# One GpSimd instruction of 512 columns in place of two of 256 for the low part of a feed-forward weight operand

## The chip, the cores and the metric

The kernel runs on one core of one Trainium2 chip. Five engines work side by side on that core, each with its own instruction stream, and tell each other by semaphores when a step is done: TensorE (PE) multiplies matrices, VectorE (DVE), ScalarE (ACT) and GpSimd (POOL) work element by element on 128 partitions, SyncE (SP) starts the DMA transfers. The metric is the device time in microseconds (us), less is better.

## The reference, cut to what matters

The reference is one step of a two-layer decoder trunk in fp32 on 512 prompt tokens and 64 sample tokens (576 columns in all). Each layer is a mixer and a SwiGLU feed-forward block; the change is in the feed-forward block alone:

```python
D_FF = ((-(-8 * D_MODEL // 3) + 255) // 256) * 256      # 2816 for D_MODEL = 1024
for i in range(DEPTH):                                   # DEPTH = 2
    ...
    h = rmsnorm(x, w['norm_ffn'][i])
    f = (jax.nn.silu(h @ w['ffn_w_gate'][i]) * (h @ w['ffn_w_up'][i])) @ w['ffn_w_down'][i]
    x = x + f.astype(x.dtype)
```

## The kernel before, in words

Every fp32 product is made of three faster ones. An operand is split into a high part (a rounded copy) and a low part (what the rounding lost), and `high*high + high*low + low*high` is added up in PSUM. For a weight operand ACT writes the high part (`operand_hi`, L784, tile `ring_hi`), and then GpSimd or VectorE writes the low part by a subtraction (`operand_lo`, tile `ring_lo`): GpSimd on L797 in pieces of 256 columns, VectorE on L792 in one instruction of 512. Both tiles are rings of seven slots, so ACT may begin an operand only when the one seven places earlier has been multiplied.

The feed-forward block of a layer takes its 22 column tiles (of 128 columns each) of gate and up in this way: two tiles plainly, and twenty in ten rounds of two, by a scheme with seven products in place of eight for a 2x2 block matrix. A round has 14 operands of 128x512, seven for gate (g) and seven for up (u). In the order in which they are split and multiplied they are P1g, P3u of the round before, P7g, P4u of the round before, P6g, P2g, P5g, P1u, P3g, P7u, P4g, P6u, P2u, P5u. P1, P2, P4 and half of the raw weights come straight from the DMA buffer `raw`; P7, P5, P6 and P3 are the sums S3, S1, S2 and S4, which VectorE makes of two raw blocks each (`sums`, L1188, in the order S1, S3, S2, S4; S3 overwrites a raw block, the other three go to `w_sum`). Of the 14 low parts VectorE makes P3g, P4g, P5u and P4u (`BY_VECTOR`), GpSimd the other ten. The rounds come in chunks of 3, 4 and 3; after each chunk the block's down product is added for that chunk (16 operands of 128x512, in the last chunk 128x384, GpSimd's in pieces of 256 and 128). A round that is not the first of its chunk is called a later round: seven in each layer.

No planner sets the order: each engine's instructions stand in the order in which the code issues them. In a later round VectorE's order is: the four sums of up, the low part of P3g, `h1` and `h2` (L1257, L1263: up times the activated gate, for the round before), the low part of P4g, two hidden low parts (`hidden_low`, L1167), the low part of P5u, `fg1` (L1240: it reads P3g's result from PSUM), the four sums of gate for the next round, `fg2` (L1245), the low part of P4u. The raw buffer has four slots; the transfer of the next weights into a slot is started by SP when the low parts of the operands in it are made (`given_back`), the fourth slot's (up) after the low part of P4u. On ACT stands, behind the high part of `h1` (L1043), the high parts of P7u and P4g and then the copy `f_s` (L1078), for which TensorE waits before it multiplies P5g.

Before the block lies a normalisation whose squares GpSimd adds up (`add_square`, L694, tile `n_ss`); GpSimd makes two plain operands' low parts ahead of its last addition, while VectorE writes the low parts of the normalised input (`late_low`, L670).

Of the kernel before, what the change touches and what calls it, by code (L numbers as in the profile page):

```python
# [7 lines left out]
F32 = mybir.dt.float32  # L8
F32R = mybir.dt.float32r
ALU = mybir.AluOpType  # L10
# [4 lines left out]
P = 128  # L15
# [297 lines left out]
def build(nc, x_prompt, x_sample, state_conv_a, state_conv_qkv, state_delta, state_ret, norm_mix, norm_ffn,  # L313
# [6 lines left out]
    with ctx:  # L320
        def sb(stack, name, shape, dt=F32):
            return stack.enter_context(nc.sbuf_tensor(name, [P] + shape, dt))

        def sem(name):
            return ctx.enter_context(nc.semaphore(name))
# [6 lines left out]
        ring_hi = sb(ctx, "ring_hi", [RING, KT * P // 2], F32R)  # L332
        ring_lo = sb(ctx, "ring_lo", [RING, KT * P // 2], F32R)
# [119 lines left out]
        f_low = [sem("ffn_w_lo_gpsimd"), sem("ffn_w_lo_vector")]  # L453
# [292 lines left out]
        def operand(layer, op):  # L746

            key = feed.ops[op]
            if key[0] == "plain":
                return raw[:, PLAIN_RAW[layer][key[1]], key[2] * 512:(key[2] + 1) * 512]  # L750
            if key[0] == "round":
                b = "gu".index(key[2][2])
                return {"1": raw[:, 2 * b, 0:512], "2": raw[:, 2 * b, 512:1024], "4": raw[:, 2 * b + 1, 512:1024],
                        "7": raw[:, 2 * b + 1, 0:512], "5": w_sum[:, b, 0, :], "6": w_sum[:, b, 1, :],
                        "3": w_sum[:, b, 2, :]}[key[2][1]]
            n = WIDTHS[key[1]] * P // 2
            return raw[:, key[2] % 4, key[3] * n:(key[3] + 1) * n]
# [28 lines left out]
        def operand_lo(eng, layer, op):  # L786

            src, r = operand(layer, op), feed.slot(layer, op)
            n = src.shape[1]
            eng.wait_ge(f_hi, feed.n(layer, op) + 1)  # L790
            if feed.on_vector[op]:
                nc.vector.tensor_tensor(ring_lo[:, r, 0:n], src, ring_hi[:, r, 0:n].bitcast(F32), ALU.subtract)\  # L792
                    .then_inc(f_low[1], 1)
                return
            for a in range(0, n, 2 * P):
                piece = slice(a, min(a + 2 * P, n))
                ins = nc.gpsimd.tensor_tensor(ring_lo[:, r, piece], src[:, piece], ring_hi[:, r, piece].bitcast(F32),  # L797
                                              ALU.subtract)
            ins.then_inc(f_low[0], 1)

        def operand_low(eng, layer, op):

# [310 lines left out]
        def ffn_gpsimd(pool, layer):  # L1113
            k = 2 * layer + 1

            def own(first, last):
                for op in range(first, last):
                    if not feed.on_vector[op]:
                        operand_lo(pool, layer, op)
# [30 lines left out]
        def ffn_vector(dve, layer):  # L1150
# [73 lines left out]
            def low_of(q, name):  # L1224
                operand_lo(dve, layer, feed.at["round", q, name])
# [50 lines left out]
            for q in range(feed.rounds):  # L1276
# [23 lines left out]
                if c == last:  # L1300
                    operand_lo(dve, layer, feed.down(c, 0, 1))
# [1223 lines left out]
```

## Time and profile before

| what | value |
|---|---|
| median of 3 runs | 1863.39 us (1854.48 to 1870.08) |
| the profiled execution's own time | 1870.2 us |
| its span, first to last instruction | 1868.4 us |
| busy: PE, DVE, ACT, POOL | 95%, 54%, 41%, 53% of the span |
| mean granted TensorE clock | 0.968 of full speed |

The span is what the views of the trace cover; 1.8 us of the execution's own time lie around it. The feed-forward block of the first layer lies from about 466 to 886 us of the span, that of the second from about 1424 to 1844 us. A busy PE is not one at its peak, since its matmuls overlap.

### The profile page before, as it was taken

What the parts mean: (1) busy time and instruction counts of PE and PEld (TensorE: products, weight loads), DVE (VectorE), ACT (ScalarE), POOL (GpSimd) and SP (SyncE); (2) the same over time, 40 slices, a digit from 0 to 9 for tenths busy, and PEclk for the clock granted to TensorE, in tenths of its full rate; (3) what the DMA queues carried; (4) which work ended last, traced back from release to release, by engine and by line L of the source; (5) the groups of instructions that cost most, each with busy time, mean ns of one, the idle gap of its engine ahead of it and who ended that gap; (6) DMA issues with size and microseconds to landing.
All of it is one profiled execution on the core that took longest, in us unless ns stands there. A gap on an engine that the chain in (4) does not pass through costs nothing.

```text
span 1868.4 us, 33278 instructions
## 1 busy us (share of the span) xinstructions
PE 1767.1 (95%) x12827; PEld 1705.4 (91%) x12827; DVE 1014.0 (54%) x1395; ACT 764.5 (41%) x1218; POOL 981.1 (53%) x1135
## 2 busy tenths in 40 slices
PE   8999999998899999999999999999997899999997
PEld 6898998987799999999999999999996899999996
DVE  3445454455674574575453455355355764664664
ACT  4626243343543353344333243323326452552441
POOL 3544435354786676574443353344335875775652
PEclk8899998998999999999999999999998999999998
DMA  5112121211123223122341442344142232233221
GB/s 153 46 35 80 45 69 45 70 56 47 56 81 113 69 82 111 57 82 77 109 119 56 119 119 85 89 120 119 56 120 87 68 101 81 73 95 94 79 80 51
DMA packets 254342, 154.03 MB, mean 82 GB/s; under 512 B 5136, under 2 KB 246549, under 8 KB 254240
## 3 DMA queue, kind: packets, MB, share of 16 engines
q1 hardware_dynamic: 239888, 140.25, 26.3%
q10 hardware_dynamic: 14352, 12.39, 2.0%
q8 instruction: 68, 1.11, 0.2%
q14 instruction: 34, 0.28, 0.0%
HBM read 138.26 MB, written 14.36 MB: 82 GB/s over the span
## 4 chain that ended last, share of the span: by engine, by line
PE 38%; issue 17%; POOL 11%; DVE 8%; ACT 3%; DMA 2%; ACTq 0%; POOLq 0%; DVEq 0%; SPq 0%
PE acc L561 19%; PE acc L904 13%; POOL ring_lo L553 9%; PE mx L904 4%; DVE w_sum L1188 3%; DMA raw<-in_ffn_w_up 1%; PE mx L2191 1%; DVE raw L1188 1%; POOL n_ss L694 1%; ACT ring_hi L784 1%; PE mx L1554 1%; DVE h_raw L1257 0%; POOL ring_lo L797 0%; DVE t_lo L1163 0%; DVE yT L715 0%
## 5 line engine op out<-in xcount | busy, mean ns | idle before, releaser
L553 POOL TENSOR_TENSOR ring_lo<-raw,ring_hi 128x256 fp32r<-128x256 f32 x404 | 314.4, 810 | 515.1 <-ACT ring_hi L545 515.1
L797 POOL TENSOR_TENSOR ring_lo<-raw,ring_hi 128x256 fp32r<-128x256 f32 (+1 forms) x432 | 377.3, 898 | 204.6 <-ACT ring_hi L784 203.9
L561 PE MATMUL acc<-xn_hi,ring_hi 128*128 128x288 f32 x1328 | 310.7, 316 | 14.6 <-POOL ring_lo L553 7.5
L561 PE MATMUL acc<-xn_hi,ring_lo 128*128 128x288 f32 x1328 | 290.1, 301 | 0.0
L561 PE MATMUL acc<-xn_lo,ring_hi 128*128 128x288 f32 x1328 | 289.1, 300 | 0.0
L561 PEld LDWEIGHTS acc<-xn_hi,ring_hi 128*128 128x128 f32 x1328 | 217.1, 193 | 30.4 <-issue 17.5
L784 ACT ACTIVATE ring_hi<-raw 128x512 fp32r<-128x512 f32 (+1 forms) x272 | 163.3, 612 | 174.5 <-PE acc L561 125.6
L561 PEld LDWEIGHTS acc<-xn_hi,ring_lo 128*128 128x128 f32 x1328 | 219.1, 193 | 0.0
L561 PEld LDWEIGHTS acc<-xn_lo,ring_hi 128*128 128x128 f32 x1328 | 218.2, 193 | 0.0
L545 ACT ACTIVATE ring_hi<-raw 128x1024 fp32r<-128x1024 f32 x101 | 106.3, 1055 | 164.0 <-PE acc L561 163.4
L797 POOL TENSOR_TENSOR ring_lo<-w_sum,ring_hi 128x256 fp32r<-128x256 f32 x160 | 153.6, 981 | 35.9 <-ACT ring_hi L784 35.9
L561 PE MATMUL acc<-h_hi,ring_lo 128*128 128x288 f32 x704 | 151.4, 296 | 0.0
L561 PE MATMUL acc<-h_lo,ring_hi 128*128 128x288 f32 x704 | 151.3, 296 | 0.0
L561 PE MATMUL acc<-h_hi,ring_hi 128*128 128x288 f32 x704 | 151.3, 296 | 0.0
L904 PE MATMUL acc<-xn_hi,ring_hi 128*128 128x288 f32 x480 | 143.4, 299 | 7.2 <-DVE f_g L1210 7.2
L904 PE MATMUL acc<-xn_lo,ring_hi 128*128 128x288 f32 x480 | 142.9, 298 | 0.0
L904 PE MATMUL acc<-xn_hi,ring_lo 128*128 128x288 f32 x480 | 142.7, 297 | 0.0
L904 PE MATMUL acc<-t_hi,ring_hi 128*128 128x288 f32 x320 | 97.2, 304 | 23.4 <-ACT f_s L1078 19.7
L561 PEld LDWEIGHTS acc<-h_hi,ring_hi 128*128 128x128 f32 x704 | 113.0, 188 | 0.0
L561 PEld LDWEIGHTS acc<-h_hi,ring_lo 128*128 128x128 f32 x704 | 112.9, 188 | 0.0
L561 PEld LDWEIGHTS acc<-h_lo,ring_hi 128*128 128x128 f32 x704 | 112.8, 188 | 0.0
L904 PEld LDWEIGHTS acc<-xn_hi,ring_hi 128*128 128x128 f32 x480 | 91.6, 191 | 7.7 <-DVE f_g L1210 7.7
(382 smaller groups left out, 3858.0 us busy)
## 6 DMA issues: line engine op xcount, KB each, us to landing
raw<-in_odd_w_in SPq DMA_DIRECT2D x48, 512.0 KB, 3.9
raw<-in_ffn_w_gate SPq DMA_DIRECT2D x44, 512.0 KB, 3.8
raw<-in_ffn_w_up SPq DMA_DIRECT2D x44, 512.0 KB, 3.8
raw<-in_ffn_w_down SPq DMA_DIRECT2D x32, 512.0 KB, 4.0
raw<-in_even_w_in SPq DMA_DIRECT2D x29, 512.0 KB, 4.1
r_s<-in_state_ret SPq DMA_DIRECT2D x8, 1024.0 KB, 5.6
raw<-in_odd_w_out SPq DMA_DIRECT2D x16, 512.0 KB, 3.8
out<-r_s ACTq DMA_DIRECT2D x8, 1024.0 KB, 4.5
```

The lines of the kernel that those rows point to most:

```text
L545: nc.scalar.activation(w_hi[:, d, 0:n * P], raw[:, s, 0:n * P], ACT.Copy).then_inc(hi_ready, 1)
L553: ins = nc.gpsimd.tensor_tensor(w_lo[:, d, piece], raw[:, s, piece], w_hi[:, d, piece].bitcast(F32), ALU.subtract)
L561: ins = nc.tensor.matmul(out, w, mv[:, tokens], start=first and n == 0, stop=last and n == 2)
L694: nc.gpsimd.tensor_tensor(n_ss[:, :], n_ss[:, :], n_sq[:, t % 2, :], ALU.add).then_inc(q_ss, 1)
L784: nc.scalar.activation(ring_hi[:, feed.slot(layer, op), 0:src.shape[1]], src, ACT.Copy).then_inc(f_hi, 1)
L797: ins = nc.gpsimd.tensor_tensor(ring_lo[:, r, piece], src[:, piece], ring_hi[:, r, piece].bitcast(F32), ALU.subtract)
L904: ins = nc.tensor.matmul(out, w, mv[:, j, :], start=start and j == 0 and n == 0, stop=stop and j == KT // 2 - 1 and n == 2, skip_group_che ...
L1188: s_sum.done(nc.vector.tensor_tensor(out, one, other, op), name + "gu"[b])
L1554: return nc.tensor.matmul(out, lhs, rhs, start=start, stop=stop)
L2191: return nc.tensor.matmul(out, lhs, rhs, start=start, stop=stop)
```

## The change: one piece for the whole operand

GpSimd's loop over pieces of 256 columns becomes one instruction over all columns of the operand (512, and 384 in the last chunk's down product). The increment of the semaphore `f_low[0]`, which before hung on the last piece, hangs on the one instruction. VectorE's branch, the other engines, and the split of the mixers' weights (`split_lo`, L553, pieces of 256) stay as they are. Behind the change all lines carry numbers lower by three.

```diff
                 nc.vector.tensor_tensor(ring_lo[:, r, 0:n], src, ring_hi[:, r, 0:n].bitcast(F32), ALU.subtract)\
                     .then_inc(f_low[1], 1)
                 return
-            for a in range(0, n, 2 * P):
-                piece = slice(a, min(a + 2 * P, n))
-                ins = nc.gpsimd.tensor_tensor(ring_lo[:, r, piece], src[:, piece], ring_hi[:, r, piece].bitcast(F32),
-                                              ALU.subtract)
-            ins.then_inc(f_low[0], 1)
+            nc.gpsimd.tensor_tensor(ring_lo[:, r, 0:n], src, ring_hi[:, r, 0:n].bitcast(F32), ALU.subtract)\
+                .then_inc(f_low[0], 1)
```

## Rows read from the trace of the kernel before

**Rows 1.** Groups of GpSimd's instructions by line and form, whole span.
```profile
line engine op names shapes xcount | busy us, mean ns | idle before us <-releasers
L797 POOL TENSOR_TENSOR ring_lo<-raw,ring_hi 128x256 fp32r<-128x256 f32 x416 | 367.1, 907 | 204.6 <-ACT ring_hi L784 203.9
...
L2431 POOL TENSOR_TENSOR bm<-dm,ce 128x512 f32<-128x512 f32 x28 | 35.7, 1281 | 6.4 <-PE mx L2191 6.4
```

**Rows 2.** TensorE's waits in the rounds of layer one, 510 to 870 us.
```profile
PE acc L904 <- ACT f_s L1078: 10.9, 7, 2.0
```

**Rows 3.** TensorE's waits in the rounds of layer two, 1470 to 1845 us.
```profile
PE acc L904 <- ACT f_s L1078: 8.8, 7, 1.8
```

**Rows 4.** The chain that ended last, 628 to 730 us: start, length, what.
```profile
680.54 0.76 DVE h_raw L1257
...
683.01 0.40 ACT f_s L1078
...
683.46 5.04 PE acc L904 x36
```

**Rows 5.** VectorE in order of time, one later round, 657 to 683.5 us.
```profile
start us, us, engine line op out<-in xcount [idle before <-releaser]
...
659.13 0.73 DVE L792 TENSOR_TENSOR ring_lo<-raw,ring_hi 128x512 fp32r<-128x512 f32 x1 [0.63 <-ACT ring_hi L784]
659.79 2.50 DVE L1167 TENSOR_TENSOR h_lo<-h_raw,h_hi 128x576 fp32r<-128x576 f32 x2
...
662.82 0.69 DVE L792 TENSOR_TENSOR ring_lo<-w_sum,ring_hi 128x512 fp32r<-128x512 f32 x1
664.48 0.76 DVE L1240 TENSOR_TENSOR f_g<-acc,n_rs 128x576 f32<-128x576 f32 x1 [0.97 <-PE acc L904]
665.27 0.79 DVE L1188 TENSOR_TENSOR w_sum<-raw 128x512 f32<-128x512 f32 x1
...
668.39 1.11 DVE L1188 TENSOR_TENSOR w_sum<-raw,w_sum 128x512 f32<-128x512 f32 x1
...
670.83 0.69 DVE L792 TENSOR_TENSOR ring_lo<-raw,ring_hi 128x512 fp32r<-128x512 f32 x1
...
675.65 1.23 DVE L1188 TENSOR_TENSOR w_sum<-raw 128x512 f32<-128x512 f32 x1 [2.24 <-DMA raw<-in_ffn_w_up]
...
679.93 0.69 DVE L792 TENSOR_TENSOR ring_lo<-w_sum,ring_hi 128x512 fp32r<-128x512 f32 x1
```

**Rows 6.** GpSimd in order of time, the same round.
```profile
658.59 1.87 POOL L797 TENSOR_TENSOR ring_lo<-raw,ring_hi 128x256 fp32r<-128x256 f32 x2 [5.49 <-ACT ring_hi L784]
...
666.62 2.33 POOL L797 TENSOR_TENSOR ring_lo<-w_sum,ring_hi 128x256 fp32r<-128x256 f32 x2
...
672.11 1.44 POOL L797 TENSOR_TENSOR ring_lo<-w_sum,ring_hi 128x256 fp32r<-128x256 f32 x2 [1.31 <-ACT ring_hi L784]
673.51 1.44 POOL L797 TENSOR_TENSOR ring_lo<-raw,ring_hi 128x256 fp32r<-128x256 f32 x2
```

**Rows 7.** ScalarE in order of time, 664 to 673 us of the same round.
```profile
664.56 0.63 ACT L784 ACTIVATE ring_hi<-w_sum 128x512 fp32r<-128x512 f32 x1 [0.76 <-PE acc L904]
...
667.25 1.17 ACT L784 ACTIVATE ring_hi<-raw 128x512 fp32r<-128x512 f32 x2 [0.46 <-DVE raw L1188]
```

**Rows 8.** VectorE in order of time ahead of layer one's first round, 497 to 506 us.
```profile
496.58 0.69 DVE L1188 TENSOR_TENSOR w_sum<-w_sum,raw 128x512 f32<-128x512 f32 x1
497.31 1.25 DVE L1188 TENSOR_TENSOR w_sum<-raw,w_sum 128x512 f32<-128x512 f32 x1
```

**Rows 9.** GpSimd in order of time, the same stretch.
```profile
497.29 1.86 POOL L797 TENSOR_TENSOR ring_lo<-raw,ring_hi 128x256 fp32r<-128x256 f32 x2 [4.20 <-ACT ring_hi L784]
```

**Rows 10.** GpSimd in order of time, normalisation of layer one, 462 to 475.2 us.
```profile
463.27 1.75 POOL L694 TENSOR_TENSOR n_ss<-n_ss,n_sq 128x576 f32<-128x576 f32 x1 [0.15 <-ACT n_sq L658]
...
468.76 4.88 POOL L797 TENSOR_TENSOR ring_lo<-raw,ring_hi 128x256 fp32r<-128x256 f32 x4
```

**Rows 11.** VectorE in order of time, the same stretch.
```profile
462.38 1.34 DVE L670 SCALAR_TENSOR_TENSOR xn_lo<-x,cols,xn_hi 128x576 fp32r<-128x576 f32 x1
```

**Rows 12.** VectorE in order of time, first round of the second chunk, 639 to 647 us.
```profile
640.78 0.69 DVE L1188 TENSOR_TENSOR w_sum<-raw 128x512 f32<-128x512 f32 x1
...
643.79 1.11 DVE L1188 TENSOR_TENSOR w_sum<-raw,w_sum 128x512 f32<-128x512 f32 x1
```

**Rows 13.** GpSimd in order of time, the same round, 639 to 654 us.
```profile
647.50 1.43 POOL L797 TENSOR_TENSOR ring_lo<-w_sum,ring_hi 128x256 fp32r<-128x256 f32 x2 [2.01 <-ACT ring_hi L784]
```

**Rows 14.** Busy time by stretch behind two of the waits; PEclk is the granted clock.
```profile
core 0: us, PE busy (x) PEld busy (x) DVE busy (x) ACT busy (x) POOL busy (x), PEclk, DMA share, GB/s
...
537.50:541.00 3.50, 3.50 (x26) 3.50 (x27) 3.40 (x5) 2.51 (x6) 3.50 (x4) 1.00 0.49 141
829.50:833.00 3.50, 3.48 (x15) 3.48 (x16) 2.88 (x3) 1.90 (x5) 3.50 (x4) 0.53 0.41 112
```

## The prediction, as made before the change was run

> **What bounds the kernel now.** I read TensorE's waits first, then the chain that ended last, then the engines of one later round against each other in order of time.
>
> In the rounds TensorE waits for one thing: seven times a layer for `f_s`, 10.9 us in layer one and 8.8 us in layer two, at most 2.0 us at once [rows 2, 3]. These 19.7 us are all that the rounds could give back. The chain shows what is late there [rows 4]: `h1` on VectorE at 680.54, then ACT (high part of `h1`, two high parts, `f_s` until 683.41), then TensorE at 683.46. The idle mark of `f_s` names ACT, but ACT stood behind `h1`, and `h1` behind VectorE's own queue: the low part of P3g ends at 679.93 + 0.69 = 680.62 [rows 5], at which time `h1` is under way. (Matmuls follow each other every 0.13 us, so the chain always finds one that ended just before `h1`; P3u, which `h1` reads, was long done.)
>
> So a later round is a loop through VectorE. Follow it in [rows 5]: P3g is multiplied and `fg1` starts at 664.48; the four sums of gate run 665.27 to 669.50; `fg2`; the low part of P4u until 671.52, which frees the raw slot; the transfer; the first sum of up starts at 675.65 when it has landed, 4.13 us behind that low part; three more sums; the low part of P3g until 680.62; `h1`. Whatever VectorE loses or wins on this path, TensorE's wait gains or loses. GpSimd is not on it: it idles 5.49 us before its first operand of the round and 1.31 us in the middle [rows 6]. It acts on the path only by slowing VectorE: S4 needs 1.11 us where the same sum alone needs 0.69 [rows 5, 8].
>
> **The change: prices.** Four are needed.
>
> First, GpSimd undisturbed. A pair of pieces takes 1.44 us and the next operand starts 1.40 us after it [rows 6]. One instruction of 512 columns takes 1.28 us, from the masks' product, which is fp32 on two SBUF inputs too [rows 1]; less the same overlap of 0.04 us it is 1.24 from start to start. GpSimd gains 0.16 us an operand, on an engine that waits for ACT anyway.
>
> Second, VectorE against GpSimd. When GpSimd was first by 0.02 us, VectorE's S4 took 1.25 in place of 0.69 us: it sat out the piece [rows 8, 9]. In the loop, GpSimd's pair ends at 666.62 + 2.33 = 668.95 and S4 at 668.39 + 1.11 = 669.50 [rows 5, 6]: a VectorE instruction of 512 columns that was held ends 0.55 us after the piece, one of 576 by its width 0.62.
>
> Third, GpSimd behind VectorE. The third sum ends at about 668.36 (S4 starts at 668.39), and the piece that it held ends at 668.95: 0.59 us later, for 256 columns. For 576 columns it is 463.27 + 1.75 less 462.38 + 1.34, 1.30 us [rows 10, 11]. For 512 I interpolate 1.16.
>
> Fourth, in alternation a VectorE instruction therefore costs 0.59 + 0.55 = 1.14 us against pieces of 256, and 1.16 + 0.55 = 1.71 against 512. Two narrow pieces give GpSimd's operand away in two collisions of 0.42 us for VectorE, one wide piece in one of about 1.0. The sum of both is nearly equal; what changes is which VectorE instruction is hit, and when GpSimd runs out of work.
>
> On this the Trainium skill, SBUF — State Buffer, section "Who interferes with whom", says that the shared port is an exclusive lock held for the whole instruction and that the loser fully blocks. The trace agrees on who is blocked, but shows 0.55 us for the rest of an instruction that takes 0.69 alone, so 0.14 of it overlaps. By the page's rule taken literally every collision would cost VectorE 0.14 more, and as the path below has five in place of seven, each of the eight long rounds would come out 0.28 lower and the total 2.2 us lower.
>
> **The change: one later round, replayed.** Start at 658.59 as before, with GpSimd's operands in order A to J (P7u, P6u, P2u, P1g, P3u, P7g, P6g, P2g, P5g, P1u).
>
> A runs until 659.87. The low part of P4g (ready at 659.13) waits for it and ends at 660.42. B, held, ends at 661.58; the first hidden low part at 662.20; C 663.36; the second 663.98 (before, both were done at 659.79 + 2.50 = 662.29). D ends at 665.14, and the low part of P5u, held by it, at 665.69; before it ended at 663.51 and VectorE then idled 0.97 us for P3g [rows 5]. So `fg1` starts at 665.72, 1.24 us late, and takes 0.76: it reads PSUM and is not hit. S1 is ready at 666.51; E, whose high part is there at 665.19 [rows 7], ran behind the low part of P5u until 666.85, so S1 ends at 667.40. Now GpSimd is empty: F is P7g, made of S3. S3 ends at 668.13 and S2 at 668.85. The high part of P7g starts 0.04 us after S3 and takes 0.63 (ACT does it as soon as S3 is there [rows 7]); [rows 8, 9] show the same sequence, S3, S2 beside the high part, and F 0.02 us ahead of S4. So F wins again and S4 waits out a whole operand: F ends at 668.87 + 1.28 = 670.15, S4 at 670.70, 1.20 later than before. The low part of P4u and the transfer move by 1.20, the first sum of up to 676.85.
>
> G comes 1.28 us after the start of the low part of P4u (670.83 to 672.11 [rows 5, 6]), so at 673.31, then H, I, J every 1.24: I ends at 677.07. The first sum of up ends at 677.62, J at 678.78, the second sum at 679.33; the rest is free at 0.73 each: 681.5 for the low part of P3g, against 680.62. The shorter queue gives back 0.3 of the 1.2: **+0.87 us**.
>
> In the first round of a chunk nothing is queued ahead of S1, which starts with E at 640.78 and takes its 0.69 [rows 12]. E ends at 642.63, S3 at 643.18, S2 at 643.91; F wins against S4, which ends at 645.76 where it ended at 644.90 [rows 12]: +0.86. G starts at 647.50 + 0.86 [rows 13] and J ends at 653.36 just as the sums of up start, 0.86 late at 653.38, so they are all free; before, the first of them lost 0.44 to J. That leaves **+0.42 us**.
>
> Of the fourteen waits six are of this second kind (one a chunk), eight of the first: 8 x 0.87 + 6 x 0.42 = 9.5 us.
>
> **The change: the rest.** In the normalisation four pieces and `late_low` alternate for 4.88 us [rows 10]; two wide pieces take 2 x (1.16 + 0.62) = 3.56, but the last addition, before undisturbed, is then held by `late_low` and loses 0.6: about 0.7 us won in layer one, 0.2 in layer two, where less of it was disturbed. Ahead of the first round S4 of gate loses 0.56 more to the piece that was first by 0.02 [rows 8, 9], and the next instruction as much again: 1.1 us in each layer. Net +1.3 us. In the down products TensorE has no wait that GpSimd or VectorE ends, so nothing is counted; the cover there is several microseconds of matmuls for each output tile. The low parts that GpSimd makes are done microseconds before TensorE needs them, and I cost their earlier end at nothing.
>
> Sum: +10.8 us. The profiled execution took 1870.2 us, 6.8 above the median; the change in it would be to 1881, on the median 1874.
>
> **Rivals.** (1) No loss: the tie at S4 goes to VectorE. It hangs on 0.02 us [rows 8, 9]. Then S4 ends 0.05 us late and the shorter queue leaves the up sums 0.26 us early: 14 x -0.26 + 1.3 - 1.1 = -3.4, 1860 us. For it: the margin. Against: both stretches have the same steps, so the margin should repeat.
>
> (2) Slower by over 1%: the clock. Behind one of the seven waits of layer one the granted clock was 0.53 over 3.5 us and 15 matmuls ran, behind the longest it was 1.00 with 26 [rows 14]: the 1.2 GHz level costs 11 x 0.135 = 1.5 us. Longer waits should meet it more often. Of the 1.5 us, 1.24 vanish where `fg1` is late by VectorE anyway; where it isn't, they add up. If half of the fourteen pay in full, 10.5 us come on top: 1885. It decides from about five such rounds. For it: waits of 1.0 to 2.0 us grow to 1.4 to 2.9. Against: 2.0 us drew no drop in its own place.
>
> (3) Faster by over 1%: VectorE gets free early enough to close TensorE's waits, at most -19.7 us, 1845. It would need GpSimd empty before every sum; it has ten operands a round in both kernels.
>
> **How the numbers follow.** Forecast (0 to +18 us): 0.50; rival 1: 0.24; rival 2: 0.22; rival 3: 0.04. The predicted time is 1874. The range reaches from rival 1 (1860, less 3 us for the scatter of the runs) to 14 x (0.87 + 0.26) + 1.3 = 17 us with 7 us of scatter, 1857 to 1888. One per cent, 18.6 us, is about what a measurement of this kernel can tell from no change (its three runs spread over 15.6 us): faster 0.04, same 0.74, slower 0.22.
>
> **What the changed profile would show.** One GpSimd instruction of 512 columns at 1.28 us where undisturbed; S4 of gate at about 1.8 us and the other gate sums but the first at 0.69; `fg1` with no idle time before it in later rounds; TensorE's waits for `f_s` at 13 to 15 us a layer. I am wrong if S4 stays at 0.69 (rival 1), if the waits shrink, or if TensorE's time grows elsewhere, above all in the down products.

## The result, and the profile after

The changed kernel took 1883.91 us in the median of 4 runs (1879.31 to 1890.03), the kernel before 1863.87 in the same session: ratio 1.0114, 95% interval 1.0062 to 1.0166. A second session of 6 runs gave 1.0119 (1.0092 to 1.0147). The kernel became 1.1 to 1.2% slower. That is 1874 us missed by 10 us upwards, inside the range, and where rival 2 lay (1885). The profiled execution took 1882.38 us, its span 1880.6.

GpSimd's instruction is what was priced, 1.28 to 1.30 us where nothing holds it; the mean of the group below is 1.40. By form, whole span, with columns as in [rows 1]:

```profile
L795 POOL TENSOR_TENSOR ring_lo<-raw,ring_hi 128x512 fp32r<-128x512 f32 x200 | 279.3, 1401 | 278.9 <-ACT ring_hi L784 278.4
```

GpSimd is busy 871.5 us of the span, 46% where it was 53%. TensorE still waits for one thing in the rounds, but longer. Its waits in the rounds of layer one and, below, of layer two, against [rows 2, 3]:

```profile
PE acc L901 <- ACT f_s L1075: 12.9, 7, 1.8
```

```profile
PE acc L901 <- ACT f_s L1075: 13.1, 7, 2.0
```

26.0 us in place of 19.7. Single waits were 0.97 to 2.03 us; now all fourteen are 1.83 to 1.97. A later round of layer two on VectorE, in order of time, to be read against [rows 5]:

```profile
1648.19 0.75 DVE L1254 TENSOR_TENSOR h_raw<-acc,f_g 128x576 f32<-128x576 f32 x1
...
1656.20 1.23 DVE L792 TENSOR_TENSOR ring_lo<-w_sum,ring_hi 128x512 fp32r<-128x512 f32 x1
1657.35 0.74 DVE L1237 TENSOR_TENSOR f_g<-acc,n_rs 128x576 f32<-128x576 f32 x1
1658.13 1.00 DVE L1185 TENSOR_TENSOR w_sum<-raw 128x512 f32<-128x512 f32 x1
1659.17 0.69 DVE L1185 TENSOR_TENSOR raw<-raw 128x512 f32<-128x512 f32 x1
...
1660.62 1.82 DVE L1185 TENSOR_TENSOR w_sum<-raw,w_sum 128x512 f32<-128x512 f32 x1
...
1668.63 0.75 DVE L1185 TENSOR_TENSOR w_sum<-raw 128x512 f32<-128x512 f32 x1 [2.34 <-DMA raw<-in_ffn_w_up]
1669.42 1.67 DVE L1185 TENSOR_TENSOR raw<-raw 128x512 f32<-128x512 f32 x1
...
1672.57 0.69 DVE L792 TENSOR_TENSOR ring_lo<-w_sum,ring_hi 128x512 fp32r<-128x512 f32 x1
```

GpSimd in the same round, against [rows 6]:

```profile
1656.97 1.61 POOL L795 TENSOR_TENSOR ring_lo<-w_sum,ring_hi 128x512 fp32r<-128x512 f32 x1
1660.61 1.29 POOL L795 TENSOR_TENSOR ring_lo<-raw,ring_hi 128x512 fp32r<-128x512 f32 x1 [2.02 <-ACT ring_hi L784]
...
1668.80 1.73 POOL L795 TENSOR_TENSOR ring_lo<-raw,ring_hi 128x512 fp32r<-128x512 f32 x1
```

`fg1` has no idle time before it, P7g is ahead of S4 by 0.01 us, and S4 needs 1.82. In most rounds, though, something else happens. Busy time by stretch, columns as in [rows 14]: first a round of layer one and 3.4 us in it behind the wait, then the round above and 3.4 us in the same place:

```profile
650.00:676.03 26.03, 24.19 (x171) 23.96 (x169) 20.44 (x23) 12.45 (x24) 14.58 (x10) 0.93 0.29 81
653.20:656.60 3.40, 3.40 (x16) 3.40 (x16) 3.37 (x3) 1.92 (x5) 3.33 (x3) 0.50 0.41 113
1648.19:1673.18 24.99, 23.07 (x172) 22.59 (x170) 20.11 (x24) 12.38 (x24) 14.36 (x10) 1.00 0.29 85
1651.20:1654.60 3.40, 3.40 (x26) 3.40 (x27) 3.37 (x3) 2.42 (x6) 3.34 (x3) 1.00 0.31 89
```

Behind nine of the fourteen waits the granted clock falls to 0.50 for about 3.4 us, the 1.2 GHz level, and 16 matmuls run where 26 did. In the kernel before that happened once.

**A ruler for the rounds.** `h1` on VectorE starts once a round, so the time from one `h1` to the next measures every part of the loop. In a run there are eight steps from a later round to a later round (long), six to the last `h1` of a chunk, which comes in the down product (last), and four across a down product and a first round (turn). Sums over a profiled run, each worked out from the starts of the twenty `h1`:

| kernel | mean long step | 8 long | 6 last | 4 turns | sum |
|---|---|---|---|---|---|
| before | 24.03 | 192.2 | 125.4 | 306.4 | 624.0 |
| changed | 25.78 | 206.3 | 128.5 | 308.7 | 643.4 |
| changed, second session | 25.40 | 203.2 | 129.8 | 308.7 | 641.7 |
| fillers on TensorE | 25.01 | 200.1 | 123.8 | 308.7 | 632.5 |
| P7 in two pieces | 24.28 | 194.2 | 123.8 | 306.7 | 624.7 |
| rounds in two pieces | 24.39 | 195.1 | 125.3 | 306.5 | 627.0 |
| S3 last | 24.20 | 193.6 | 123.8 | 305.6 | 623.0 |
| one hold | 24.01 | 192.1 | 123.7 | 304.7 | 620.4 |
| one hold, pieces of 256 | 24.07 | 192.6 | 123.7 | 305.1 | 621.3 |
| pieces of 128 | 23.15 | 185.2 | 126.2 | 302.4 | 613.8 |
| two holds | 22.92 | 183.4 | 123.8 | 302.0 | 609.2 |
| two holds, pieces of 256 | 23.34 | 186.7 | 123.7 | 300.9 | 611.3 |

The change adds 19.5 us here, all but the whole difference of the medians (20.0). The two profiled executions as wholes lie only 12.2 us apart (spans of 1868.4 and 1880.6), mainly because ahead of the first of these `h1` the kernel before took 8.7 us more (534.56 against 525.85 us of the span), at a mean granted clock of 0.93 there against 0.95. What lies outside the ruler came to between 1231 and 1248 us in the twelve profiled runs (before 1244, changed 1237 and 1233, fillers 1248), so a single execution shows an effect less well than its ruler does. The long steps of the changed kernel come in two sizes: 24.99 and 25.02 twice, 26.03 to 26.06 six times, the latter with a fall of the clock.

### The profile page after: what moved, and what is told of

It is laid out like the page before. It is cut to its first block, busy times and chain, and to the rows that moved or that the text cites. A ratio compares the mean times of both kernels' runs of the same rounds, so it can differ in the third digit from the quotient of the medians.

```text
span 1880.6 us, 32982 instructions
## 1 busy us (share of the span) xinstructions
PE 1767.6 (94%) x12827; PEld 1705.7 (91%) x12827; DVE 1066.3 (57%) x1395; ACT 762.3 (41%) x1218; POOL 871.5 (46%) x839
## 3 DMA queue, kind: packets, MB, share of 16 engines
q8 instruction: 68, 1.11, 0.2%
## 4 chain that ended last, share of the span: by engine, by line
PE 46%; issue 16%; POOL 10%; DVE 4%; ACT 3%; DMA 0%; POOLq 0%; ACTq 0%; DVEq 0%
PE acc L561 19%; PE acc L901 18%; POOL ring_lo L553 9%; PE mx L901 7%; PE mx L2188 1%; POOL n_ss L694 1%; ACT ring_hi L784 1%; DVE w_sum L1185 1%; PE mx L1551 1%; DVE t_lo L1160 0%; DVE yT L715 0%; ACT f_s L1075 0%; ACT xg_b L1031 0%; ACT xg_a L1031 0%; DMA out<-y_out 0%
## 5 line engine op out<-in xcount | busy, mean ns | idle before, releaser
L553 POOL TENSOR_TENSOR ring_lo<-raw,ring_hi 128x256 fp32r<-128x256 f32 x404 | 313.9, 809 | 512.5 <-ACT ring_hi L545 512.5
L795 POOL TENSOR_TENSOR ring_lo<-raw,ring_hi 128x512 fp32r<-128x512 f32 (+1 forms) x216 | 297.9, 1383 | 298.0 <-ACT ring_hi L784 297.5
L795 POOL TENSOR_TENSOR ring_lo<-w_sum,ring_hi 128x512 fp32r<-128x512 f32 x80 | 116.7, 1458 | 67.7 <-ACT ring_hi L784 65.6
```

What stands on the lines that cost most here:

```text
L553: ins = nc.gpsimd.tensor_tensor(w_lo[:, d, piece], raw[:, s, piece], w_hi[:, d, piece].bitcast(F32), ALU.subtract)
L795: nc.gpsimd.tensor_tensor(ring_lo[:, r, 0:n], src, ring_hi[:, r, 0:n].bitcast(F32), ALU.subtract)\
```

## Experiments

Theory A was: a later round is a loop through VectorE, the one wide piece of P7g costs S4 of gate its length, and TensorE's longer wait draws the lower granted clock, which costs again. All ratios are to the kernel before, from the same session.

**P7 alone in two pieces.**

```diff
-nc.gpsimd.tensor_tensor(ring_lo[:, r, 0:n], src, ring_hi[:, r, 0:n].bitcast(F32), ALU.subtract)\
-    .then_inc(f_low[0], 1)
+width = 2 * P if feed.ops[op][0] == "round" and feed.ops[op][2] in ("P7g", "P7u") else 4 * P
+for a in range(0, n, width):
+    piece = slice(a, min(a + width, n))
+    ins = nc.gpsimd.tensor_tensor(ring_lo[:, r, piece], src[:, piece], ring_hi[:, r, piece].bitcast(F32), ALU.subtract)
+ins.then_inc(f_low[0], 1)
```

> The changed kernel, but P7g and P7u (the operands beside which S4 of gate and of up stands) are made in two pieces of 256 again; all other operands stay in one piece. Theory A (a later round is a loop through VectorE, S4 of gate sits out the whole piece of P7g, and the longer wait of TensorE draws the lower granted clock): S4 of gate falls from 1.8 to 1.1 to 1.25 us, TensorE's wait for f_s to about 1.3 us, the granted clock falls behind at most three of the fourteen waits in place of nine, and the time comes to 1862 to 1870 us, 12 to 20 below the changed kernel. Rival B (the total of collisions counts, or GpSimd's later start of its queue, not this one piece): S4 falls, but another VectorE instruction loses the same; waits stay at 1.8 us and the time at 1878 to 1886.

Measured: 1860.69 us, ratio 1.0018 (1.0001 to 1.0034). Waits for `f_s` 11.4 and 11.0 us, 1.6 each in the mean where 1.3 was expected, and the clock fell behind none of the fourteen. `fg1`, S3 and S4 of gate, on VectorE in order of time:

```profile
651.67 0.76 DVE L1241 TENSOR_TENSOR f_g<-acc,n_rs 128x576 f32<-128x576 f32 x1
...
653.49 1.67 DVE L1189 TENSOR_TENSOR raw<-raw 128x512 f32<-128x512 f32 x1
...
655.92 1.27 DVE L1189 TENSOR_TENSOR w_sum<-raw,w_sum 128x512 f32<-128x512 f32 x1
```

Two operands of fourteen in a round make the whole loss; with these narrow the other wide pieces cost some 3 us by the ratio (0.0018 of 1861, 0 to 6 by its interval) and 0.7 by the ruler. But it is not S4 alone. S4 falls by 0.55, to 1.27; S3, at 0.69 in the round shown above, now sits out the wide P3u and takes 1.67, which is the move that rival B had. What makes up for it is `fg1`, 8.00 us behind `h1` (643.67) in place of 9.16: P7u runs beside the low part of P4g, not beside S4 of up, and narrow it holds that low part less (0.73 in place of 1.28). Rival B's waits and time did not come.

**All operands of the rounds in two pieces,** one piece only in the plain operands and the down products. In the same loop:

```diff
-width = 4 * P
+width = 2 * P if feed.ops[op][0] == "round" else 4 * P
```

> The changed kernel, but every operand of the rounds is in two pieces of 256 again; one piece only in the plain operands (normalisation and ahead of the first round) and the down products. Theory A: the rounds are as in the kernel before, waits 1.0 to 2.0 us, and only the normalisation and the stretch ahead of the first round keep their +1 us: 1862 to 1868 us. Rival C (a good part of the loss lies in the down products or the normalisation): 1872 us or more.

Measured: 1861.78 us, ratio 1.0013 (0.9998 to 1.0028), with three falls of the clock behind the waits (of 2.74, 2.07 and 2.08 us). Nothing of size lies outside the rounds; rival C falls.

**Work for TensorE while it waits.**

```diff
 def fifth(q, b):
+    if b == 0 and not feed.first_round(q):
+        for _ in range(16):
+            nc.tensor.matmul(acc[:, 0, 0, 0:224], xn_hi[:, 0, 0:P], xn_hi[:, 0, 0:224], ...)
     r_act.wait(pe, now(q), ("u2g", "u2u")[b])
```

> The changed kernel, and TensorE multiplies 16 extra matmuls of 224 columns into unused columns of PSUM while it would wait for f_s ahead of P5g of each later round; their result is used by nothing. They take an estimated 1.6 us of the wait of 1.84. Theory A: f_s comes when it came before, TensorE's remaining idle time there is below 0.4 us, the granted clock does not fall behind the waits (nine times in the changed kernel, 1.5 us each), so the time is 10 to 14 us below the changed kernel, 1868 to 1874. Rival D (the lower clock follows from something else than TensorE's idle time, or costs the round nothing because VectorE is late anyway): within 4 us of the changed kernel, 1879 to 1887.

Measured: 1872.35 us, ratio 1.0074 (1.0053 to 1.0096). One filled wait, TensorE in order of time:

```profile
534.98 1.94 PE L947 MATMUL acc<-xn_hi 128*128 128x224 f32 x16
537.08 0.40 PE L901 MATMUL acc<-t_hi,ring_hi 128*128 128x288 f32 x1 [0.16 <-ACT f_s L1079]
```

In nine of the fourteen places `f_s` still comes last, by 0.2 us, so the loop through VectorE is as long as ever; but the clock fell behind none of the fourteen waits, and all eight long steps are 24.99 to 25.02 us. Useless work made the kernel some 8 us faster than the changed one (1.0119 less 1.0074, of 1858 us; the two ratios are from different sessions, and the ruler has 9 and 11), a little less than expected. It separates the two costs: 25.01 less 24.03, 0.98 us a long step, is the path, and the rest up to 25.78 is the clock. Rival D falls. The Trainium skill, TensorE: Matmul & The Clock Gate, section "Part 1: The HAM clock gate (the "warmup" mystery)", says that the throttled state is the default and that activity releases it; these runs agree: the same fourteen places, busy, show no fall.

**The changed kernel again,** in another session.

> The changed kernel once more, with more rounds and on the same chip as the runs it is compared with. Theory A (eight more drops of the granted clock of 1.5 us each, and 6 us of longer waits): ratio to the kernel before 1.009 to 1.012, and the granted clock again falls behind about nine of the fourteen waits, each of them about 1.84 us. Rival D (the drops of the one profile were an accident, and the time comes from elsewhere): a ratio of 1.010 with five drops or fewer.

Measured: 1879.33 us, ratio 1.0119 (1.0092 to 1.0147), waits of 1.83 to 2.01 us, the clock down behind seven of the fourteen. The falls return, not in the same rounds: a wait of 2.01 us drew one, and so did one of 1.84, while others of 1.83 and of 1.96 did not.

**S3 as the last sum,** so that P7, made of S3, cannot start before S4 is done.

```diff
-SUMS = ("S1g", "S3g", "S2g", "S4g", ...)
+SUMS = ("S1g", "S2g", "S4g", "S3g", ...)   # the order of the four instructions, and SyncE's wait for the last, too
```

> The changed kernel with the sums of gate and of up in the order S1, S2, S4, S3, so that GpSimd's P7 (made of S3) cannot start before S4 is done. Theory A: S4 takes 0.69 us and no sum of gate but the first is hit; P7g starts about 1.5 us after the end of S4. If the low part of P4u is then ahead of it, the path is 1.1 us shorter than in the changed kernel, the waits fall to about 0.7 us, no drop of the clock, 1850 to 1860 us. If P7g is first and hits the low part of P4u, the collision has only moved: waits of 1.4 to 1.8 us, 1865 to 1880 us. Rival B (the sum of collisions counts, whoever is hit): within 4 us of the changed kernel.

Measured: 1860.33 us, ratio 0.9999 (0.9977 to 1.0021), no fall of the clock in the rounds. S4, the low part of P4u and the first sum of up on VectorE:

```profile
662.55 0.69 DVE L1185 TENSOR_TENSOR w_sum<-raw,w_sum 128x512 f32<-128x512 f32 x1
...
665.30 1.25 DVE L792 TENSOR_TENSOR ring_lo<-raw,ring_hi 128x512 fp32r<-128x512 f32 x1
...
670.48 1.73 DVE L1185 TENSOR_TENSOR w_sum<-raw 128x512 f32<-128x512 f32 x1 [2.16 <-POOL ring_lo L795]
```

The collision moved to the low part of P4u, as the second case expected, but cost 0.56 there and not 1.13, since half of the piece had run beside `fg2`. The first sum of up sits out P1u, as the second did before. The waits behind `h1` came to 1.0 us rather than 1.4 to 1.8 (others of 0.3 us came up in the middle of the rounds), so the time was better than that case gave.

**One hold: GpSimd waits for S4 of gate before P7g.**

```diff
+if feed.ops[op][0] == "round" and feed.ops[op][2] == "P7g":
+    s_sum.wait(eng, layer * feed.rounds + feed.ops[op][1], "S4g")
```

> The changed kernel, but GpSimd waits for S4 of gate before it makes the low part of P7g, so that this piece of 512 cannot run beside S4. By the rows of the changed kernel S4 then ends about 1.1 us earlier, P7g runs beside the two instructions that read PSUM, and its end (1.3 us behind S4) falls together with the start of the low part of P4u. Theory A: S4 0.69 us, low part of P4u 0.69 to 0.9 us, waits for f_s at most 1.2 us, no drop of the clock behind them: 1850 to 1862 us, below the changed kernel by 20 or more. Rival B (the low part of P4u or the first sums of up lose what S4 wins): waits stay at 1.4 us or more, 1865 us or more.

Measured: 1856.34 us, ratio 0.9988 (0.9970 to 1.0005); waits of 0.7 to 1.3 us but one of 1.93, which alone drew a fall of the clock. VectorE's S4, low part of P4u and second sum of up, and, below, GpSimd's P7g and P1u:

```profile
657.95 0.69 DVE L1187 TENSOR_TENSOR w_sum<-raw,w_sum 128x512 f32<-128x512 f32 x1
...
659.97 0.69 DVE L792 TENSOR_TENSOR ring_lo<-raw,ring_hi 128x512 fp32r<-128x512 f32 x1
...
665.64 1.66 DVE L1187 TENSOR_TENSOR raw<-raw 128x512 f32<-128x512 f32 x1
```

```profile
658.79 1.30 POOL L797 TENSOR_TENSOR ring_lo<-raw,ring_hi 128x512 fp32r<-128x512 f32 x1 [2.88 <-DVE w_sum L1187]
...
665.01 1.74 POOL L797 TENSOR_TENSOR ring_lo<-raw,ring_hi 128x512 fp32r<-128x512 f32 x1
```

One added wait takes back the whole loss, though every operand stays in one piece: P7g now runs beside the two instructions that read PSUM. What remains is P1u against the second sum of up.

**The same hold in the kernel before.** The same two lines, ahead of the loop over pieces of 256.

> The kernel before (pieces of 256) with the same wait of GpSimd for S4 of gate before P7g. Theory A: S4 falls from 1.11 to 0.69 us, the pieces of P7g run beside the instructions that read PSUM, and the waits fall by up to 0.4 us each: at most 14 x 0.4 = 6 us below the kernel before, 1854 to 1861 us. Rival B (the loss moves on to the low part of P4u or to the sums of up): no difference, within 3 us of the kernel before.

Measured: 1858.51 us, ratio 1.0009 (0.9989 to 1.0028); theory A expected S4 at 0.69 us and a gain of up to 6 us, so here it missed, and the time is the one that rival B had. VectorE's S4 and, below, GpSimd beside it:

```profile
658.82 1.11 DVE L1190 TENSOR_TENSOR w_sum<-raw,w_sum 128x512 f32<-128x512 f32 x1
```

```profile
657.05 2.33 POOL L799 TENSOR_TENSOR ring_lo<-w_sum,ring_hi 128x256 fp32r<-128x256 f32 x2
660.07 1.44 POOL L799 TENSOR_TENSOR ring_lo<-raw,ring_hi 128x256 fp32r<-128x256 f32 x2 [0.69 <-DVE w_sum L1190]
```

With pieces of 256 it is the operand ahead of P7g that runs beside S4, because GpSimd is still behind, as [rows 6] had shown. A hold helps only against the piece that makes the collision.

**Pieces of 128.** The loop again, for every operand:

```diff
-width = 4 * P
+width = P
```

> The changed kernel with every low part of GpSimd in pieces of 128 columns: a VectorE instruction that is held waits for a quarter of an operand. Theory A (the loss of one held instruction goes with the width of the piece): no gate sum above 1.0 us where one piece holds it, and S4 at 0.9 to 1.1 us; but a sum can be held by several pieces in turn, and GpSimd takes longer for an operand (an estimate from 0.70 us for 256 and 1.28 for 512: 4 x 0.42 = 1.7 us). Waits as in the kernel before, 1.0 to 2.0 us, time within 6 us of it. Rival B (what counts is the total time for which GpSimd holds VectorE, whatever the piece): waits of 1.8 us and more with drops of the clock, 1875 us or more.

Measured: 1856.15 us, ratio 0.9990 (0.9960 to 1.0019), single runs from 1845.72 to 1880.61. In six of the eight long steps TensorE hardly waits (22.81 to 22.95 us) and a held sum takes 0.83. In the other places:

```profile
519.37 6.47 DVE L1189 TENSOR_TENSOR w_sum<-raw 128x512 f32<-128x512 f32 x1 [1.38 <-DMA raw<-in_ffn_w_up]
...
1518.45 10.06 DVE L792 TENSOR_TENSOR ring_lo<-raw,ring_hi 128x512 fp32r<-128x512 f32 x1
```

GpSimd, in order of time beside the first of them:

```profile
518.56 1.71 POOL L798 TENSOR_TENSOR ring_lo<-w_sum,ring_hi 128x128 fp32r<-128x128 f32 x4
520.24 1.71 POOL L798 TENSOR_TENSOR ring_lo<-raw,ring_hi 128x128 fp32r<-128x128 f32 x4
521.91 1.71 POOL L798 TENSOR_TENSOR ring_lo<-w_sum,ring_hi 128x128 fp32r<-128x128 f32 x4
523.59 1.70 POOL L798 TENSOR_TENSOR ring_lo<-raw,ring_hi 128x128 fp32r<-128x128 f32 x4
```

VectorE, elsewhere let in after one piece, sat out fourteen and more in a row, until GpSimd had no operand ready. Rival B falls, but theory A's "a quarter of an operand" isn't safe either.

**Two holds: P1u as well, behind `h1`.**

```diff
 if feed.ops[op][0] == "round" and feed.ops[op][2] == "P7g":
     s_sum.wait(eng, layer * feed.rounds + feed.ops[op][1], "S4g")
+if feed.ops[op][0] == "round" and feed.ops[op][2] == "P1u" and not feed.first_round(feed.ops[op][1]):
+    r_dve.wait(eng, layer * feed.rounds + feed.ops[op][1] - 1, "h1")
```

> The changed kernel with the wait for S4 of gate before P7g, and in later rounds a second one: GpSimd waits for h1 of the round before it makes the low part of P1u, the last operand of the round, which held the second sum of up (1.66 us in place of 0.69). Theory A (the loop through VectorE sets the round, and a wide piece costs only where it stands beside a VectorE instruction on that loop): all sums of up but the first take 0.69 us, the waits for f_s fall from 1.2 to 0.1 to 0.5 us in the eight longer rounds, which shorten from 23.9 to 22.9 to 23.2 us; time 1846 to 1852 us, 5 to 10 below the kernel with one wait. Rival E (TensorE or ACT sets the round by then, or P1u, made late, is waited for by TensorE): 1854 us or more.

Measured: 1844.92 us (1837.12 to 1852.19), a little under what was expected, ratio 0.9915 (0.9881 to 0.9949): 0.85% below the kernel before and 2% below the changed one (0.9915 over 1.0119). Long steps 22.91 to 22.93 us; TensorE's waits in layer one:

```profile
PE acc L905 <- ACT f_s L1079: 2.9, 6, 1.0
```

VectorE's sums of up behind the first, and the low part of P4u, are all free:

```profile
660.35 0.69 DVE L1189 TENSOR_TENSOR w_sum<-raw,w_sum 128x512 f32<-128x512 f32 x1
...
662.37 0.69 DVE L792 TENSOR_TENSOR ring_lo<-raw,ring_hi 128x512 fp32r<-128x512 f32 x1
...
666.96 1.04 DVE L1189 TENSOR_TENSOR w_sum<-raw 128x512 f32<-128x512 f32 x1 [2.08 <-DMA raw<-in_ffn_w_up]
668.04 0.69 DVE L1189 TENSOR_TENSOR raw<-raw 128x512 f32<-128x512 f32 x1
```

**Two holds with pieces of 256.** The same four lines, ahead of the loop over pieces of 256 of the kernel before.

> The kernel before (pieces of 256) with the same two waits. Theory A: the place of the pieces counts, not their width; the sums of gate behind the first and of up behind the first take 0.69 us here too, and the time is within 5 us of the kernel with two waits and one piece, 1846 to 1854 us. Rival F (the width itself costs or saves): it differs from that kernel by more than 8 us, either way.

Measured: 1845.31 us, ratio 0.9936 (0.9914 to 0.9959), waits in layer one:

```profile
PE acc L908 <- ACT f_s L1082: 4.1, 5, 1.2
```

The sums are not all free, though that was expected: S3 of gate still takes 1.11 us in most rounds, and the long steps come to 23.34 us, 0.42 more than with one piece; the turns are 1.1 us shorter in sum. The intervals of the two times overlap, so with the two waits no difference by width can be told in the time. Both beat both kernels of this case.

## Why the prediction came out as it did

**The bound and the loop: right.** Everything that shortened VectorE's path from the first sum of gate to `h1` shortened the round, down to 22.9 us, where TensorE's waits are nearly gone.

**The replay of a later round: right to 0.1 us** where the clock stays up. From the start of `h1` the prediction put `fg1` at +9.26, the end of S4 at +14.24, the first sum of up at +20.39 and the end of the low part of P3g at +25.04; the round at 1648.19 shows 9.16, 14.25, 20.44 and 25.07. The 0.02 us between P7g and S4 fell on GpSimd's side, so rival 1 is out. The term of +0.87 measured 0.98 (8 x 0.98 = 7.9 us). That of a chunk's first round, +0.42, measured 0.57 in the mean of the four turns (308.7 less 306.4). Two of the signs, `fg1` without idle time and the gate sums behind the first, but for S4, at 0.69, hold only in the two long steps without a fall of the clock.

**Where a later round loses: as replayed, and ahead of S4.** The round of [rows 5] has, before the change, `h1` and later S3 and S2 of gate:

```profile
656.46 0.75 DVE L1257 TENSOR_TENSOR h_raw<-acc,f_g 128x576 f32<-128x576 f32 x1
...
666.10 1.12 DVE L1188 TENSOR_TENSOR raw<-raw 128x512 f32<-128x512 f32 x1
667.25 1.11 DVE L1188 TENSOR_TENSOR w_sum<-w_sum,raw 128x512 f32<-128x512 f32 x1
```

S3, S2 and S4 were each held by a narrow piece. From the start of `fg1` to the end of S4 the kernel before needs 5.02 us and the changed one 5.09: the one wide piece beside S4 took the place of three narrow ones. The loss stands ahead of that: `fg1` started 8.02 us behind `h1` and now starts 9.16 behind it. The later sums give back 0.34 (4.97 and 4.63 us from the first sum of up to the end of the low part of P3g). So theory A's sentence on S4 names what can be won, not what was lost: with one hold the long steps are some 1.1 us shorter than 25.0, more than the change had added, though `fg1` stays 9.17 us behind `h1`.

**The rest, +1.3: small, and by these waits -0.1.** TensorE's waits at the end of the normalisations are 0.78 and 0.99 us shorter, where 0.7 and 0.2 were forecast, and those for the first plain `f_g` 1.08 and 0.61 us longer, where 1.1 was.

**The step that failed: the clock was left out of the sum.** It stood in rival 2, with 0.22, and the forecast took it at nothing. The fillers show what it is worth: 6.2 us in the eight long steps (206.3 less 200.1) and 4.7 in the last ones (128.5 less 123.8), 10.9; the kernel before paid 1.5 for its one fall, which leaves 9.4 for the change. Path and turns, 10.2, and this make up the 19.5 us within rounding. Rival 2 had 10.5 us for it, as seven falls at 1.5 us where there were nine at 1.04 or 1.5, and its time was the better forecast. That 1884 lies in the stated range at all is owed to the 7 us allowed for scatter; without them the range ended at 1880.5.

Two arguments kept the chance of it low. "2.0 us drew no drop in its own place" took one wait for a rule; the second session shows waits of 1.84 and 2.01 us with a fall and others of 1.83 and 1.96 without. With P7 in two pieces waits of 1.95 and 1.98 us drew none either. What decides in the single case stays open. And "of the 1.5 us, 1.24 vanish where `fg1` is late by VectorE anyway" would leave 0.25 of a fall; 1.04 remained. In a round with a fall VectorE has, in order of time:

```profile
659.52 0.76 DVE L1237 TENSOR_TENSOR f_g<-acc,n_rs 128x576 f32<-128x576 f32 x1 [0.84 <-PE acc L901]
660.31 0.69 DVE L1185 TENSOR_TENSOR w_sum<-raw 128x512 f32<-128x512 f32 x1
661.04 1.67 DVE L1185 TENSOR_TENSOR raw<-raw 128x512 f32<-128x512 f32 x1
...
663.47 1.82 DVE L1185 TENSOR_TENSOR w_sum<-raw,w_sum 128x512 f32<-128x512 f32 x1
```

`fg1` comes 9.52 us behind `h1`, 0.36 late, so the discount itself was nearly right. But the first sum now runs ahead of GpSimd's P3u, and the second sum sits out the whole of that piece, 1.67 in place of 0.69; S4 ends at +15.29. The delay met the next wide piece, and that wasn't replayed. In the last step of a chunk, where no sums follow, the full 1.5 remained (22.45 against 20.92).

## What to carry to other kernels

Two engines that hold each other up are judged by place: see which instruction on the critical loop each piece stands beside, and put wide pieces beside instructions that don't compete (here those that read PSUM: `fg2` took 0.76 us beside a wide piece, as alone) by an explicit wait. Widening the pieces without the two waits moved the kernel by +1.1%, with them by -0.85%; the waits alone, with pieces of 256, moved it by -0.64%, so the gain is theirs. When a wait of TensorE grows by half a microsecond, price the clock in the sum, and replay the round once with it down, since a delay shifts who collides with whom. A collision decided by 0.01 or 0.02 us is decided by the order of steps, and repeats: S4 of gate took 1.80 to 1.83 us in all twenty rounds of the profiled run, and in nineteen of twenty in the second session's.

## What the hardware showed that was not expected

VectorE can be kept out by GpSimd for many instructions, not one. With pieces of 128 columns three instructions of 512 took 6.47, 7.89 and 10.06 us; they sat out 14, 17 and 22 pieces in a row and each ended 0.54 or 0.55 us behind the last, as after one wide piece. Where the two alternate, a held sum took 0.83 us. The Trainium skill, SBUF — State Buffer, section "Who interferes with whom", has the shared pair of ports held for the whole instruction, and by issue order; both are seen here, except that a held instruction of 0.69 us ends 0.55 us behind the piece; but a wait over several instructions isn't said there, and what makes it was not found.

Matmuls whose result nobody uses shortened the changed kernel by about 8 us, because TensorE's clock didn't fall behind any of the fourteen waits that they filled.
